# Gate and up products of ten dense groups as pairs of 64-row matmuls on the two row halves of the array

## The edit

`dense_gate_up` runs in two phases. Each former matmul position (a weight chunk k of a slot, and one of two column halves) becomes half of a pair: two matmuls of 64 rows, one on the rows 0 to 63 and one on the rows 64 to 127, which write different banks. In the first phase rows 0 to 63 write the bank of column half 0 and rows 64 to 127 the bank of column half 1; in the second phase it is the other way round. So a bank has its sum only after the second phase. The order is gate, up (phase one), gate, up (phase two). A new semaphore `rows_swapped` makes the second phase of a slot wait for its first. `w_used` counts up in the second phase. The down products, group 0 and everything else are as before.

```diff
+            def row_tiles(first, w, wcols, tokens, out, start, stop):
+
+                for (o, h) in ((0, 0), (1, 1)) if first else ((0, 1), (1, 0)):
+                    rows = slice(h * HD, (h + 1) * HD)
+                    last = mm(out[o], w[rows, :][:, wcols[o]], tokens[rows], start and first, stop and not first)
+                return last
+
             def dense_gate_up(s, n):
 
-                for m in range(2):
-                    w = slot(s + m, 8)
-                    if n:
-                        pe.wait_ge((gate_taken, up_taken)[m], n)
-                    for f in range(2):
-                        cols = slice(f * P, (f + 1) * P)
+                for first in (True, False):
+                    for m in range(2):
+                        w = slot(s + m, 8)
+                        if first and n:
+                            pe.wait_ge((gate_taken, up_taken)[m], n)
+                        if not first:
+                            pe.wait_ge(rows_swapped, 2 * n + m + 1)
+                        cols = [slice(f * P, (f + 1) * P) for f in range(2)]
                         for k in range(KC):
-                            mm(ps[:, 2 * m + f, :], w[0][:, k, cols], hT_pair[:, k, :, :], k == 0)
+                            row_tiles(first, w[0][:, k, :], cols, hT_pair[:, k, :, :], [ps[:, 2 * m + f, :] for f in range(2)], k == 0, False)
                         for k in range(KC):
-                            last = mm(ps[:, 2 * m + f, 0:S], w[1][:, k, cols], hT[0][:, k, :], False, k == KC - 1)
-                    last.then_inc(w_used, 1)
+                            last = row_tiles(first, w[1][:, k, :], cols, hT[0][:, k, :], [ps[:, 2 * m + f, 0:S] for f in range(2)], False, k == KC - 1)
+                        last.then_inc(rows_swapped if first else w_used, 1)
```

More of the change, by code:

```diff
@@ L228, in hybrid_trunk @@
         gate_taken = sem("gate_taken")
+        rows_swapped = sem("rows_swapped")
         up_taken = sem("up_taken")
```

## The computation

```python
def dense_swiglu(h, w_gate, w_up, w_down):
    return (jax.nn.silu(h @ w_gate) * (h @ w_up)) @ w_down
...
        h = rms_norm(x, ffn_norm_g[layer])
        if layer % 2 == 0:
            i = layer // 2
            x = x + dense_swiglu(h, dense_w_gate[i], dense_w_up[i], dense_w_down[i])
```

## Baseline

| | us |
|---|---|
| median of 3 runs (lowest to highest) | 1340.79 (1340.49 to 1340.97) |
| profiled execution, span | 1339.4 |
| TensorE busy | 1330.6 (99%) |
| VectorE busy | 1126.6 (84%) |
| ScalarE busy | 933.0 (70%) |
| the ten middle groups and the down products among them | 111.21 to 277.8 |

### Profiler output for the unedited kernel

How to read it: one execution, slowest core, us unless ns; L and a number is a source line. 1 busy time by engine, 2 the same in 40 slices (tenths; PEclk the granted TensorE clock), 3 DMA queues, 4 the chain that set the end, 5 groups by cost and what they waited for, 6 DMA issues and landing times.

```text
span 1339.4 us, 16909 instructions
## 1 busy us (share of the span) xinstructions
PE 1330.6 (99%) x6957; PEld 1109.6 (83%) x6958; DVE 1126.6 (84%) x818; ACT 933.0 (70%) x787; POOL 130.5 (10%) x143
## 2 busy tenths in 40 slices
PE   9999999999999999999999999999999999999998
PEld 8879888898788888888888888888888888888886
DVE  6867666677678999998998889889888988988997
ACT  6675444465777777777777777777777777777774
POOL 3410000021047500000000000000000000000010
PEclk9999999999999999999999999999999999999999
DMA  9845555646369999999999999999999999999994
GB/s 308 254 160 190 189 190 190 189 154 197 130 214 370 393 390 388 394 358 375 398 382 365 390 393 376 376 387 382 366 394 394 369 374 390 390 366 369 395 395 182
DMA packets 199155, 430.79 MB, mean 322 GB/s; under 512 B 9768, under 2 KB 42816, under 8 KB 199072
## 3 DMA queue, kind: packets, MB, share of 16 engines
q1 hardware_dynamic: 193952, 415.40, 85.7%
q0 software_dynamic: 4576, 13.50, 2.7%
q10 hardware_dynamic: 544, 0.75, 0.2%
HBM read 417.56 MB, written 7.36 MB: 317 GB/s over the span
## 4 chain that ended last, share of the span: by engine, by line
PE 96%; DMA 1%; POOL 1%; DVE 1%; SPq 0%; ACT 0%; issue 0%; DVEq 0%; POOLq 0%
PE ps L1479 92%; PE ps L1772 2%; DMA raw<-in_w_in 1%; POOL work_b L560 1%; PE ps L1743 0%; PE ps L1505 0%; PE ps L1641 0%; DMA work_b<-in_conv_w 0%; DMA hT_both<-hpad 0%; SPq L455 0%; DVE w_low L1035 0%; DVE xr L1339 0%; ACT w_high L726 0%; PE ps L1607 0%; POOL tmp L600 0%
## 5 line engine op out<-in xcount | busy, mean ns | idle before, releaser
L1035 DVE TENSOR_TENSOR w_low<-raw,w_high 128x2048 fp32r<-128x2048 f32 x387 | 892.2, 2306 | 132.9 <-ACT w_high L726 132.5
L726 ACT ACTIVATE w_high<-raw 128x2048 fp32r<-128x2048 f32 x389 | 745.3, 1917 | 267.8 <-PE ps L1479 267.3
L1479 PE MATMUL ps<-w_high,hT_both 128*128 128x512 f32 (+1 forms) x1920 | 599.3, 389 | 0.3 <-DVE w_low L1035 0.3
L1479 PEld LDWEIGHTS ps<-w_high,hT_both 128*128 128x128 f32 x1920 | 358.8, 188 | 71.9 <-DVE w_low L1035 0.8
L1479 PE MATMUL ps<-w_low,hT_both 128*128 128x512 f32 (+1 forms) x960 | 370.7, 386 | 0.0
L1479 PE MATMUL ps<-w_high,act_both 128*128 128x512 f32 x1072 | 342.4, 391 | 0.0
L1479 PEld LDWEIGHTS ps<-w_high,act_both 128*128 128x128 f32 x1072 | 201.4, 188 | 41.5 <-issue 0.3
L1479 PEld LDWEIGHTS ps<-w_low,hT_both 128*128 128x128 f32 x960 | 180.7, 188 | 34.8
L1479 PE MATMUL ps<-w_low,act_both 128*128 128x512 f32 x536 | 208.9, 390 | 0.0
L1479 PE MATMUL ps<-hT_both,w_high 128*128 128x256 f32 (+1 forms) x640 | 140.1, 339 | 0.0
L1479 PEld LDWEIGHTS ps<-hT_both,w_high 128*128 128x128 f32 x640 | 108.9, 190 | 11.0 <-DVE hT_both L1048 0.2
(11 more groups left out here) (276 smaller groups left out, 708.0 us busy)
## 6 DMA issues: line engine op xcount, KB each, us to landing
raw<-in_moe_w_gate SPq DMA_DIRECT2D x112, 1024.0 KB, 7.9
raw<-in_moe_w_up SPq DMA_DIRECT2D x112, 1024.0 KB, 7.7
raw<-in_moe_w_down SPq DMA_DIRECT2D x112, 1024.0 KB, 7.6
raw<-in_w_in SPq DMA_DIRECT2D x13, 1024.0 KB, 5.6
raw<-in_dense_w_gate SPq DMA_DIRECT2D x11, 1024.0 KB, 5.5
raw<-in_dense_w_up SPq DMA_DIRECT2D x11, 1024.0 KB, 5.3
raw<-in_dense_w_down SPq DMA_DIRECT2D x11, 1024.0 KB, 5.0
raw<-in_w_out SPq DMA_DIRECT2D x8, 1024.0 KB, 6.8
```

The costliest lines, as they stand in the source:

```text
L726: act.activation(w_part[0][:, s % PART_RING, :], raw[:, s % RAW_RING, :], ACT.Copy).then_inc(w_high_done, 1)
L1035: dve.tensor_tensor(w_part[1][:, q, :], raw[:, r, :], w_part[0][:, q, :], ALU.subtract).then_inc(w_low_done, 1)
L1479: return pe.matmul(out_, lhsT, rhs, start=start, stop=stop, skip_group_check=True)
```

## Expected

TensorE was taken as the bound. The terms 0 + 3.8 + 0.95 + 1.1 = 5.85 us gave a span of 1345.2 and a median of 1346.6 us, slower by 0.43%; range 1340.0 to 1356.0, forecast case 50%.

## Measured

The kernel now needs 0.52% more time.

| | before | changed |
|---|---|---|
| median, us (lowest to highest, 4 runs each) | 1340.64 (1340.47 to 1340.97) | 1347.72 (1346.94 to 1347.99) |
| ratio (95% interval) | | 1.0052 (1.0039 to 1.0065) |
| profiled execution, span, us | 1339.4 | 1346.0 |
| from the first gate-up matmul of the ten groups to the first transpose behind the dense stage, us | 170.70 | 176.94 |

The change makes the kernel 7.1 us slower (5.2 to 8.7 by the interval), 0.5%; 1346.6 had been predicted. Beside a kernel of the experiments it was run again and took 1348.14 us (ratio 1.0058, 1.0042 to 1.0073).

What follows compares the result with a forecast made beforehand.

Steps and rivals of the forecast that it cites:

- Part 1: Gate and up products: both halves of a pair run side by side, so a group's columns take the same 10.24 us.
- Part 2: Time paid beyond the columns in gate and up products: pairs keep 14 ns like full-array matmuls, so nothing is added.
- B: Rival for the dense pairs: 3 ns beyond the columns instead of 14, as in the scores, 216 and 112 ns; 17%.
- B2: Rival: as B, and two tiling changes a group cost next to nothing in fp32r; -4.35 us, 1336.4, faster; 7%.
- C: Rival for the dense pairs: each half's weight load holds up both streams; 14.85 us more, 1355.6; 18%.
- Part 3: Ten groups, changes between full array and row halves: 20 at 0.19 us, 3.8 us more, bounds 3.2 and 4.0.
- Part 4: First middle group: up slot wanted 2.8 us sooner, so TensorE stands still about 0.95 us, once.
- Part 5: Last group: gate slot freed 2.8 us later, so the last down product waits 1.1 us, once (0.8 to 1.3).

Runs made afterwards that it cites:

- run of two changes: Gate, up and down products as pairs from the second to the ninth group, outer groups whole, against the kernel before: 1341.92 us, ratio 1.0004.

## Afterwards

### Why the prediction was right, and where it was off

**Part 1, the columns:** right. The 213.3 ns for 512 columns stands in no row of the kernel before; the rows of the lone halves at a granted clock of 0.50 lead to it (5.12 us / 24). **Part 2, nothing for the pairs:** right, 0 to the accuracy of the rows; rivals B and B2 (216 and 112 ns a pair) and C (242 and 134) all fall with the rows at 132.04 and 132.99, 230 and 119 ns a pair, and with the run of two changes. No run shows the 3 ns beyond the columns that B and B2 gave to a pair, nor the 6.4 us in B2's sum; the pairs gained nothing. The 14 ns appear at 128 rows, at pairs and at one lone half, so pairing does not remove them. What sets the pairs of the scores apart is their type: 217 ns for 256 columns, where the dense pairs take 119. A whole-array matmul in plain f32 has the scores' distance too, as far as 0.01 us can tell, so the 217 ns do not come from the pairing. It is a single matmul in the program (L1663), shown as two records, and these start 0.60 - 0.38 = 0.22 us apart, like the 217 ns of the scores:

```profile
72.50 0.60 PE L1479 MATMUL ps<-gnorm,mean_w 128*128 128x256 f32 x2
```

This also corrects a reading of the prediction. With 8 heads and two layers the program has 16 score matmuls of 256 columns, and the earlier trace rows counts 32: a plain f32 matmul has two records. The eight records at 53.61 are two pairs, not four, and a pair takes 2 x 217 = 434 ns. That the halves run side by side holds for this reading too, since the two records of one whole-array matmul stand 0.22 us apart as well; so the sum did not suffer.

Weight loads in row halves and in the whole array were covered alike: in the changed kernel's dense stage they last 185 and 188 ns, and in both cases the matmuls of 512 columns stand 230 ns from start to start. The whole-array load too goes on while the matmul ahead streams: in the kernel before 0.19 us from 139.33 us on, 0.12 us of it ahead of its own matmul. So do the loads of both halves in the scores: eight of them, 188 ns each, take 0.84 us from 53.40 us on, under pairs of records 217 ns apart.

**Part 3, the tiling changes:** the mechanism was right, the size a little off: 0.21 us for 0.19, 4.2 us for 3.8 in all. Its upper bound of 4.0 was too low, as I had taken the change in as 0.19 and the change back to whole fp32r matmuls as 0.20 at most; both have 0.09 us of standstill and 0.11 to 0.12 us of uncovered load (a whole-array load lasts 188 ns, one of a pair 185, one of the 32-column tiles in the earlier trace rows 110).

**Part 4, the first up slot:** right, 0.95 us for 0.95; from the end of the low part, 115.35, to the first pair it is 0.06 us (0.05 taken). **Part 5, the last activation:** right, 1.12 us for 1.1. The chain behind it came as worked out, counted from the last group's start at 266.40: the gate sum began after 8.71 us (8.74 worked out), the low part in the up sum's way ended after 13.05 (13.08), and the activation's low part after 17.90 (17.96). The eight groups between showed no wait, and the waits for `rows_swapped` cost nothing.

**The sum:** with TensorE busy for 99% of the span all that it lost (6.27 us by the account) came in full, 6.24 us in the stage for 5.85; the term that was mis-sized is part 3. The median moved by 7.1 us, and 1347.72 lies 0.2 us above the 1345.5 to 1347.5 that the prediction gave to its forecast. The difference of 0.8 us from the stage lies within the interval. In the profiled execution 0.08 us of it is the first standstill ahead of the stage; 0.38 us more was there before the first changed instruction and isn't attributed.

### What to carry to other kernels

Two matmuls of 64 rows on the two row halves do the work of one of 128 rows in the same time (2.00 us for eight of either). They win nothing where 128 rows are there to be used. Where a contraction has only 64 rows they should pay off, since eight lone halves took the 2.00 us of eight pairs. Count the changes between tilings, not the pairs; each costs a standstill and an uncovered weight load (0.21 us here), and keeping whole stretches in one tiling removes it. When sums are finished in two phases, see what waits at the first and at the last turn of the loop: in the middle a neighbour's work hid both the earlier request and the later release, at the ends nothing did.

### What was not expected of the hardware

**A lone row half can meet the lower clock.** With one matmul of each pair left out, four of five executions had a mean granted clock of 0.991 to 0.993 and 1354.9 to 1357.5 us, the fifth, profiled, 0.999 and 1347.5. The run was repeated:

> One matmul of each pair left out, once more. The profiled execution had 1347.5 us and a mean granted clock of 0.999, four others 1355 to 1357 us and 0.991 to 0.993. If this execution is one with the low mean, its profile shows where the granted clock fell: if the idle row half is the cause, within the ten groups (111 to 280 us); distances at full clock stay 228 and 120 ns.

It had 1356.71 us, a mean of 0.991, and the profile shows the place. Busy time of the engines with counts, granted clock, DMA share and GB/s in two stretches, and the timeline there:

```profile
111.00:130.00 19.00, 18.31 (x67) 15.29 (x67) 10.15 (x8) 6.72 (x5) 0.00 (x0) 0.62 0.49 160
...
148.00:166.00 18.00, 18.00 (x94) 14.95 (x93) 12.26 (x12) 7.96 (x6) 0.00 (x0) 1.00 0.57 176
```

```profile
115.12 3.53 PE L1480 MATMUL ps<-hT_both,w_high 64*128 64x512 f32 x8 [0.69 <-DVE w_low L1036]
118.46 1.91 PE L1480 MATMUL ps<-hT_both,w_low 64*128 64x256 f32 x8
120.17 3.61 PE L1480 MATMUL ps<-hT_both,w_high 64*128 64x512 f32 x8
123.58 1.91 PE L1480 MATMUL ps<-hT_both,w_low 64*128 64x256 f32 x8
125.29 3.61 PE L1480 MATMUL ps<-hT_both,w_high 64*128 64x512 f32 x8
128.70 1.91 PE L1480 MATMUL ps<-hT_both,w_low 64*128 64x256 f32 x8
...
131.98 0.63 PE L1480 MATMUL ps<-w_low,act_both 128*128 128x512 f32 x1
...
136.56 0.40 PE L1480 MATMUL ps<-w_low,act_both 128*128 128x512 f32 x1
...
142.09 2.00 PE L1480 MATMUL ps<-hT_both,w_high 64*128 64x512 f32 x8
```

After the wait for the first up slot eight lone halves need 3.5 to 3.6 us for 2.0, and the mean granted clock is 0.50 from 122 to 130 us. All three blocks of lone halves behind the wait pass at it. The first whole-array matmuls of the down product, from 131.45 us on, still ran at it (0.50 from 131.4 to 135 us, 0.63 us at 131.98), and from about 136 us the clock is full again (1.00 from 136.2 to 140 us, 0.40 us at 136.56). In the groups after that, lone halves run at full clock (1.00 from 148 to 166 us). The stage is 186.44 us long for 177.12 at full clock, 9.3 us. With both halves at work, the changed kernel passed the same wait at full clock in both profiled executions (2.11 us for the eight pairs behind it), and its eight executions have means of 0.997 to 0.999. One execution of the lone halves, with the same wait of 0.69 us, passed it at full clock too. That the idle half makes the fall possible rests on this comparison alone; it wasn't varied further, and where the four other executions with a low mean lost their clock was not profiled.
